# The skip term read along its memory, four low parts moved on VectorE, and input copies put ahead of a high part on ScalarE

**Profiler page.** One profiled execution on the slowest core, in us unless ns is written; L12 is line 12 of the kernel. 1 busy time (PEld: TensorE's weight loads), 2 busy tenths in 40 slices (PEclk: granted clock), 3 DMA queues, 4 the chain that ended last, 5 costly groups with the idle time before them and its releaser, 6 DMA issues.

```text
span 2455.0 us, 24708 instructions
## 1 busy us (share of the span) xinstructions
PE 2123.1 (86%) x9746; PEld 1462.2 (60%) x9746; DVE 1614.1 (66%) x2445; ACT 652.9 (27%) x1029; POOL 688.5 (28%) x531
## 2 busy tenths in 40 slices
PE   9999999999999999999977777777777777777776
PEld 7888888889989989988832222222323322222222
DVE  8767687688999885665977766674445544444445
ACT  4345556434353524442111100000201000000000
POOL 0000000000000000003586545455444544445451
PEclk9999999999999999999999999999999999999999
DMA  6554444547745444567999999999999999999997
GB/s 221 190 187 165 166 167 165 197 161 214 226 149 176 159 166 156 191 241 277 406 421 422 422 421 422 421 421 422 421 422 421 421 422 422 421 422 422 421 422 319
DMA packets 105220, 755.34 MB, mean 308 GB/s; under 512 B 11793, under 2 KB 11793, under 8 KB 13841
## 3 DMA queue, kind: packets, MB, share of 16 engines
q0 software_dynamic: 74736, 544.24, 54.2%
q1 hardware_dynamic: 30080, 209.20, 23.9%
q10 hardware_dynamic: 288, 0.31, 0.0%
HBM read 751.62 MB, written 2.10 MB: 307 GB/s over the span
## 4 chain that ended last, share of the span: by engine, by line
DMA 39%; POOL 4%; PE 4%; DVE 2%; issue 2%; DVEq 0%; ACT 0%; POOLq 0%
DMA slots<-in_peer_v,slots 15%; DMA weight_raw<-in_peer_v,slots 8%; DMA operand<-in_peer_v,slots 6%; DMA rows_high<-in_peer_v,slots 4%; DMA slots<-in_peer_u,slots 4%; PE ps L882 4%; POOL operand L478 1%; DMA rows_high<-in_peer_u,slots 1%; POOL weight_raw L478 1%; POOL slots L478 1%; DMA operand<-in_peer_u,slots 1%; POOL rows_high L478 1%; DVE scan_ws L1810 0%; DVE scan_ws L1808 0%; DVE slots L1811 0%
## 5 line engine op out<-in xcount | busy, mean ns | idle before, releaser
L1336 DVE TENSOR_TENSOR weight_low<-weight_raw,weight_high 128x2048 fp32r<-128x2048 f32 x145 | 331.9, 2290 | 103.8 <-ACT weight_high L902 103.7
L882 PE MATMUL ps<-slots 128*128 128x512 f32 x630 | 292.1, 607 | 102.6 <-DMA slots<-in_peer_v,slots 101.6
L558 PE MATMUL ps<-operand_parts,weight_high 128*128 128x512 f32 x1456 | 354.9, 396 | 3.3 <-DVE slots L1322 1.2
L1277 ACT ACTIVATE slots<-ident,slots 128x128 f32<-128x128 f32 x240 | 88.4, 397 | 859.3 <-PE ps L882 674.4
L882 PE MATMUL ps<-operand,slots 128*128 128x512 f32 x520 | 238.3, 601 | 81.5 <-DMA operand<-in_peer_v,slots 81.5
L558 PEld LDWEIGHTS ps<-operand_parts,weight_high 128*128 128x128 f32 x1456 | 268.8, 188 | 61.1 <-issue 7.5
L882 PE MATMUL ps<-weight_raw,slots 128*128 128x512 f32 x512 | 234.6, 601 | 80.0 <-DMA weight_raw<-in_peer_v,slots 80.0
L902 ACT ACTIVATE weight_high<-weight_raw 128x2048 fp32r<-128x2048 f32 x145 | 276.7, 1908 | 77.7 <-PE ps L561 71.2
L1838 DVE SCALAR_TENSOR_TENSOR slots<-slots,work 128x2048 f32<-128x2048 f32 x78 | 178.8, 2292 | 167.9 <-DMA slots<-in_peer_u,slots 167.7
L882 PEld LDWEIGHTS ps<-slots 128*128 128x128 f32 x630 | 114.6, 191 | 278.8 <-issue 176.4
L1838 DVE SCALAR_TENSOR_TENSOR operand<-operand,work 128x2048 f32<-128x2048 f32 x78 | 178.3, 2292 | 147.8 <-DMA operand<-in_peer_u,slots 147.7
(11 more groups left out here) (261 smaller groups left out, 2820.5 us busy)
## 6 DMA issues: line engine op xcount, KB each, us to landing
weight_raw<-in_w_in SPq DMA_DIRECT2D x120, 1024.0 KB, 4.8
weight_raw<-in_w_out SPq DMA_DIRECT2D x32, 1024.0 KB, 4.8
weight_raw<-in_peer_w_q SPq DMA_DIRECT2D x13, 1024.0 KB, 9.1
weight_raw<-in_conv_w_out SPq DMA_DIRECT2D x8, 1024.0 KB, 5.0
weight_raw<-in_ssm_w_val SPq DMA_DIRECT2D x8, 1024.0 KB, 4.8
weight_raw<-in_ssm_w_gate SPq DMA_DIRECT2D x8, 1024.0 KB, 4.8
weight_high<-in_w_in POOLq DMA_DIRECT2D x7, 1024.0 KB, 8.6
residual_t<-in_x SPq DMA_DIRECT2D x4, 512.0 KB, 6.2
```

Source lines behind the costliest of these rows:

```text
L558: nc.tensor.matmul(out, high[:, k, :], o_parts[:, :, place(k), :], start=(k == order[0]), stop=False)
L882: mm = nc.tensor.matmul(ps_v[:, c, :], diag[:, n % 16, :], rows[b][:, c * 512:(c + 1) * 512], start=False, stop=stop, skip_group_check=True)
L1277: nc.scalar.activation(diag[:, n % 16, :], ident[:, :], ACT.Copy, scale=pick_w[:, g:g + 1]).then_inc(diag_ready, 1)
L1336: v.tensor_tensor(w_low[:, s % NSLAB, :], w_raw[:, s % NSLAB, :], w_high[:, i % NHIGH, :], ALU.subtract).then_inc(w_low_ready, 1)
```

**Starting point.**

| | before |
|---|---|
| time, median of 3 runs | 2455.32 us (2455.14 to 2457.85) |
| the profiled execution | 2456.84 us, span 2455.0 us |
| mean granted TensorE clock | 0.995 of full speed |
| PE (TensorE matmul) busy | 2123.1 us (86%) |
| DVE (VectorE) busy | 1614.1 us (66%) |
| ACT (ScalarE) busy | 652.9 us (27%) |
| DMA share, last half of the span | 0.9 or more in the page's slices, 421 to 422 GB/s in most |

**Computes.**

```
def conformer_conv(a, w_dw, b_dw, ln_g, ln_b, w_pw):
    glu = a[..., :CONV_WIDTH_2] * jax.nn.sigmoid(a[..., CONV_WIDTH_2:])
...
    y = y + b_dw.astype(glu.dtype)
    y = jax.nn.silu(layernorm(y, ln_g, ln_b))
    return y @ w_pw

def s5_ssm(u, a_re, a_im, log_dt, b_re, b_im, c_re, c_im, d_skip, w_val, w_gate):
...
    bu = jnp.einsum('gph,bsgh->bsgp', b_bar, ug.astype(jnp.complex64))
...
    _, states = lax.associative_scan(combine, (a_seq, bu), axis=1)
    y = (jnp.einsum('ghp,bsgp->bsgh', c_re.astype(jnp.float32), jnp.real(states))
         - jnp.einsum('ghp,bsgp->bsgh', c_im.astype(jnp.float32), jnp.imag(states)))
    y = y.reshape(bsz, seq, SSM_WIDTH) + d_skip.astype(jnp.float32) * uf
    z = jax.nn.gelu(y).astype(u.dtype)
    return (z @ w_val) * jax.nn.sigmoid(z @ w_gate)

    gates = jax.nn.sigmoid(gate_in + b_gate[l]).reshape(bsz, seq, N_BRANCHES, D_MODEL)
    merged = gates[:, :, 0, :] * branch_conv + gates[:, :, 1, :] * branch_ssm
```

**Patch.** The skip term's matmul now reads its tokens in memory order and writes its PSUM bank in steps of 16 elements; before, it read in steps of 16 and wrote in order. Four low parts come at other places: that of the second split branch tile inside the second convolution after lag 18, that of the first two gate tiles one lag earlier (after lags 0 and 6), and that of the 28th gate tile inside the scaling of the layer norm, right behind the reciprocal; the three behind it move up one step of the scan, and the last keeps its step. On ScalarE the copies of the state space inputs come ahead of the high part that is made in place; this changes the order in one iteration only, the one for the fourth input tile.

```
--- before.py
+++ after.py
@@ -159,8 +159,8 @@
 
 LN_MEAN, LN_SQUARE, LN_VAR, LN_OUT = 19, 22, 23, 27
 SSM_OUT, SSM_IN, SSM_OUT_CV = 1, 5, 13
-LOW_LAGS = ((1, 7, 13, 19, 25), (3, 7, 12, 16, 20, 25, 29), (4, 9, 13, 17, 22, 26, 30))
-LOW_STEPS = (1, 2, 3, 4, 6, 7, 8, 9, 11, 12, 13, 14, 15)
+LOW_LAGS = ((0, 6, 13, 19, 25), (3, 7, 12, 16, 20, 25, 29), (4, 9, 13, 17, 22, 26, 30))
+LOW_STEPS = (1, 2, 3, 4, 6, 7, 8, 9, 10, 11, 12, 13, 15)
 LAM_AFTER = 14
 
 MAGIC = 12582912.0
@@ -722,8 +722,8 @@
                 for n in range(4):
                     a = 4 * half + n
                     pe.wait_ge(skip_ready, a + 1)
-                    nc.tensor.matmul(ps_bu[n][:, 0:T].rearrange("p (j k) -> p j k", j=CHUNK), skip_diag[:, n, :],
-                                     slot(SSM0 + a).rearrange("p (k j) -> p j k", j=CHUNK), start=True, stop=False, skip_group_check=True)
+                    nc.tensor.matmul(ps_bu[n][:, 0:T].rearrange("p (j k) -> p k j", j=CHUNK), skip_diag[:, n, :],
+                                     slot(SSM0 + a).rearrange("p (k j) -> p k j", j=CHUNK), start=True, stop=False, skip_group_check=True)
                     for c in range(2):
                         for j in range(4):
                             mm = nc.tensor.matmul(ps_bu[n][32 * j:32 * j + 32, 0:T].rearrange("p (j k) -> p j k", j=CHUNK), ct[:, c, a, 32 * j:32 * j + 32],
@@ -1111,11 +1111,11 @@
                     split_high(SPLIT_BRANCH + t - SPLIT_AT + 3)
                 elif t in (SPLIT_AT, SPLIT_AT + 1):
                     split_high(SPLIT_BRANCH + t - SPLIT_AT + 2)
+                if first <= t < first + 4:
+                    ssm_inputs(t - first)
                 if t + 3 in LOW_BY_DMA:
                     split_in_place(LOW_BY_DMA.index(t + 3))
-                if first <= t < first + 4:
-                    ssm_inputs(t - first)
-                elif first + 4 <= t < first + 8:
+                if first + 4 <= t < first + 8:
                     if t == first + 4:
                         act.wait_ge(rstd_ready, 12)
                     skip_matrix(t - first - 4)
@@ -1657,7 +1657,7 @@
                 own.wait()
                 v.tensor_copy(small[:, 41 + half:42 + half], small[:, 0:1]).then_inc(scanned, 1)
 
-            def conv(first, count, low, lags):
+            def conv(first, count, low, lags, base=SPLIT_GATE):
 
                 for n in range(first, first + count):
                     dve.wait_ge(proj_freed, freed(TILE_IN2 + BRANCH.index(("sig", n)) + 1))
@@ -1673,7 +1673,7 @@
                             own.step(v.scalar_tensor_tensor(out=y[:, lag:T], in0=u[:, 0:T - lag], scalar=w, in1=y[:, lag:T],
                                                             op0=ALU.mult, op1=ALU.add))
                     if lag in lags:
-                        split_low(SPLIT_GATE + low + lags.index(lag))
+                        split_low(base + low + lags.index(lag))
                 own.wait()
 
             def centre():
@@ -1688,6 +1688,7 @@
 
                 dve.wait_ge(rooted, 14)
                 v.reciprocal(ln_rstd, sdev[:, 0:T]).then_inc(rstd_ready, 1)
+                split_low(SPLIT_GATE + 19 + LOW_STEPS.index(10))
                 dve.wait_ge(rstd_ready, 14)
                 for n in range(KH):
                     v.scalar_tensor_tensor(out=slot(CONV0 + n), in0=slot(CONV0 + n), scalar=params[:, C_LNG + n:C_LNG + n + 1],
@@ -1701,12 +1702,12 @@
 
             def beside_scan(j):
 
-                if j in LOW_STEPS:
-                    split_low(SPLIT_GATE + 19 + LOW_STEPS.index(j))
-                elif j == 5:
+                if j == 5:
                     centre()
                 elif j == 10:
                     scale_conv()
+                elif j in LOW_STEPS:
+                    split_low(SPLIT_GATE + 19 + LOW_STEPS.index(j))
 
             def gate_values(u):
 
@@ -1725,8 +1726,8 @@
                 operand_low(O_GATE + k + 1, normed_in[:, k, :], k)
             conv(0, 1, 0, ())
             split_low(SPLIT_BRANCH)
-            conv(1, 1, 0, ())
-            for n in range(1, 4):
+            conv(1, 1, 1, (18,), SPLIT_BRANCH)
+            for n in range(2, 4):
                 split_low(SPLIT_BRANCH + n)
             scan(0)
             conv(2, 2, 0, LOW_LAGS[0])
```

**Outcome.** New time over old: 0.9964, so close to no change.

| | before | after |
|---|---|---|
| time, median of 8 runs | 2455.66 us (2455.14 to 2458.10) | 2447.19 us (2446.80 to 2448.73) |
| ratio | | 0.9964, 95% interval 0.9956 to 0.9973 |
| profiled execution: span | 2455.0 us | 2445.3 us |
| TensorE busy | 2123.1 us | 2117.2 us |
| VectorE busy | 1614.1 us | 1613.9 us |

The kernel is 8.47 us (0.36%) faster by the medians. The spans differ by more, 9.7 us. That extra is not the change's: it lies in the first microseconds. These are the first 50 us of each kernel and the stretch from 545 to 925 us (windows: length, then busy us of TensorE, its weight loads, VectorE, ScalarE, GpSimd, then the granted clock, the DMA share and GB/s); first the kernel before, then the one after.

The account below looks back on a forecast made before the run. TensorE was taken to set the pace in this stage. Skip products 4.3 plus waits 4.0 make 8.3 us, less a few tenths for a wait elsewhere: 2455.3 - 8.1 = 2447.2 us, range 2444.0 to 2452.0.

Parts of the forecast that it names:

- TensorE sets the pace, and what it gains is kept: In this stage TensorE waits only three times, for low parts; time taken from it moves everything behind it.
- The skip products, forecast 4.3 us: Eight skip products on TensorE: in-order read saves 0.5 to 0.58 us each, about 4.3 us; strided PSUM write free.
- strongest way to a slower kernel: Strided write costs 0.5 us more per skip product, second scan held up: 2460 us; slower by over 0.2%: chance 0.04.
- The three waits, forecast 4.0 us: TensorE's waits for VectorE's low parts, 1.59, 0.89 and 1.56 us, all counted as removed: 4.0 us.
- Early enough by about one lag: Low parts on VectorE: the three come early enough by about one lag, one scaling or twelve lags.
- The input copies on ScalarE: Ahead of a high part, they start the first scan sooner, keeping the first gates' low parts early; no separate saving.
- The slack of the second scan: Scan ends about 1.6 us before TensorE needs it; TensorE 6.2 us earlier, scan about 5.5; slack shrinks but holds.

**Why the prediction came true, and where its steps did not.**

The forecast was 2447.2 us and the kernel took 2447.19 us. The nearness is partly chance: two terms were off by about 1 us each in opposite directions, two readings of the second scan were wrong and cancelled, and the forecast gain of 8.1 us (measured: 8.47) was counted from 2455.3 us, the median of three runs, where eight runs gave 2455.66.

**The main cause.** TensorE is the engine that sets the pace in the part where the change acts. Most weight tiles there are split into a high and a low part; VectorE makes the low part, and TensorE's low product needs it. The time fell because TensorE was given shorter work (eight skip products, 3.3 us) and no longer comes too early for low parts: at the second split branch tile, at the second gate tile and at the 28th it had waited, 4.0 us by the listed idle time, and it gained 4.9 us. Between the first state space input product and the end of the last output product the kernel took 382.39 us before and 374.14 us after, and the 1530 us behind that stayed the same. With all but the skip product the stretch took 377.45 us (4.94 less than before), and adding the skip product gave 3.31 more.

**TensorE sets the pace, and what it gains is kept: right.** TensorE went from 375.96 to 380.00 busy us out of 380 between 545 and 925 us, and behind the last output product both kernels take the same time (1530.26 and 1530.36 us).

**The skip products, forecast 4.3 us: mechanism right, size wrong, 3.3 us.** The prediction took the strided read as the cause and the strided write as free. A pass went from 607 to 379 ns, which is what the plain float32 passes of 256 columns take here (379 ns, the mean of 1088 in the page's rows), and writing in order too, which puts the skip term at the wrong tokens, changed neither the passes nor the stretch (374.14 us both times). The forecast's strongest way to a slower kernel, a strided write that costs more than the read did, falls with that; of its 2460 us, some 2.8 us for the second scan's wait were never worked out. The size was off since the prediction set a pair's 1.02 us, which holds the whole of its last pass, against 0.44 us, the distance from one matmul of two passes to the next in a long tile. Compared alike, blocks of one skip product and eight output products came every 2.04 us before and every 1.63 us after: 0.41 us each.

The Trainium skill, "SBUF — State Buffer", section "Door 1: The DMA port swizzle", says that SBUF has lines of 16 bytes, that accesses need at least two hits in a line for full speed, and that the stride that comes free is 4 elements for float32; the old read, in steps of 16 elements, agrees with it (607 ns a pass against 379). The Trainium skill, "PSUM — Partial Sum Buffer", section "Specifications (TRN2)", says that any access pattern in PSUM that is not contiguous slows matmuls significantly. By that rule the change would have swapped one cost for another; the traces disagree for this product: 379 ns with the write in steps of 16 elements and 379 ns with it in order. The measurement decides, for float32 passes of this kind.

**The three waits, forecast 4.0 us: all gone, but worth 4.9 us.** The prediction counted the idle time that the trace lists before the low product. A wait costs more: with only the low parts of the 28th to 31st gate tiles put back, the one listed wait is 1.55 us and the stretch 1.81 us longer; with only that of the second split branch tile put back, 1.58 us listed and 1.83 us lost. So about 0.25 us a wait come on top, 0.16 as a later start and 0.10 as a product of 2.18 us in place of 2.08. It is the same for a short wait: 0.27 us listed cost 0.52. With that the three waits make 4.8 us. The last 0.15 us came from the first gate tile, where TensorE before the change was also just too early: no idle time is listed, only a product of 2.17 us shows it.

**"Early enough by about one lag" at the second gate tile: the wrong cause.** The prediction gave the gain there to the low part's move by one lag of the convolution, and to the input copies on ScalarE only that they keep it. Here is this low part on VectorE, before and after:

```profile
669.24 2.29 DVE L1336 TENSOR_TENSOR weight_low<-weight_raw,weight_high 128x2048 fp32r<-128x2048 f32 x1
```
```profile
663.27 2.29 DVE L1336 TENSOR_TENSOR weight_low<-weight_raw,weight_high 128x2048 fp32r<-128x2048 f32 x1
```

Into the stretch these are 126.89 and 122.47 us, 4.42 us earlier. The first scan, which began 3.64 us earlier, gives most of that (1.84 of it since TensorE no longer waits at the second split branch tile, 1.80 by the input copies), and the lag 0.80, two VectorE instructions. TensorE itself comes 1.84 us earlier. After the change the low part is ready at 665.56, 1.45 us before TensorE takes it up at 667.01. With the input copies alone put back behind the high part, the wait is there again (0.27 us): the lag alone is not enough. Without the lag, by my estimate 1.45 - 0.80 = 0.65 us would be left, and no wait. That was not run, and so what the move by one lag is worth is not shown.

**The input copies on ScalarE, counted for nothing in the sum: wrong to leave unpriced.** The prediction said only that an earlier first scan keeps the low parts of the first gate tiles in time, and gave that no number. With their order alone undone the stretch is 1.66 us longer. VectorE then starts its first scan 1.80 us later, and is late at two places: at the second gate tile, which costs 0.52 us, and at the sixth, a tile that did not wait before the change: 0.90 us listed there, 1.16 lost. In the kernel after, the sixth tile's low part is ready just 0.29 us ahead of TensorE. The same place took back 0.4 us of the skip saving when the skip product was changed alone. So the parts do not add: undone one by one four of them cost 3.31, 1.66, 1.83 and 1.81 us, 8.61 together, while the whole is 8.25 with the move by one lag in it.

**The slack of the second scan, "1.6 us, shrinks but holds": the outcome right, two steps wrong.** Before the change the scan ended at 913.07 us, and TensorE started the first block that needs it at 916.67 us. The prediction read this start as that of the second block, and so had a slack of 1.6 us where it was 916.67 - 913.07 = 3.60 us. And it had the scan's end move forward by 5.5 us, since VectorE follows TensorE's tiles; it moved 3.94 us (from 370.72 to 366.78 us into the stretch), while TensorE moved 6.60 (forecast: 6.2). The slack left is 0.94 us. Part of the loss, 0.92 us, is a price of the change itself. The low parts behind the 28th gate tile moved one step of the scan earlier, so that VectorE now comes still earlier for the high part of the 31st gate tile, before ScalarE has made it, and waits 1.70 us; before the change it waited 0.78 us. ScalarE is held up by the eight activations of the convolution branch and a table load on either side, as its timeline after shows:

```profile
837.71 1.91 ACT L902 ACTIVATE weight_high<-weight_raw 128x2048 fp32r<-128x2048 f32 x1
839.63 1.28 ACT L1147 ACT_TABLE_LOAD   x1
840.93 3.31 ACT L1147 ACTIVATE slots<-slots,scan_ws 128x256 f32<-128x256 f32 x8
844.25 1.28 ACT L950 ACT_TABLE_LOAD   x1
845.55 0.48 ACT L950 ACTIVATE slots<-ps,scan_ws 128x256 f32<-128x256 f32 x1
845.92 1.90 ACT L902 ACTIVATE weight_high<-weight_raw 128x2048 fp32r<-128x2048 f32 x1
```

The last line is the high part, done at 847.82, and the low part starts at 847.85. With those low parts one step later again the wait is 0.80 us, and the scan ends 0.80 us earlier in the stretch (its slack is then 3.55 us, mostly because TensorE comes 1.81 us later). The rest of the 1.6 us between the forecast and the measured move is the third wait: VectorE last follows TensorE at the low part of the 27th gate tile, where it is 4.79 us earlier, and what TensorE gains behind that, at the 28th, no longer reaches the scan. That this slack of 0.94 us was enough, I can't claim to have worked out: with the slack that the prediction had and the moves that were measured (6.60 - 3.94 = 2.66 us against 1.6), TensorE would have waited.

**What is not the change's.** The two profiled spans differ by 9.7 us, of which about 1.5 us is the start of the program, with a granted clock of 0.97 against 1.00 in the first 50 us and the first tile 1.56 us later. The runs of one kernel spread over 2 to 4 us, so the stretch, not the span, is what separates parts of 2 us. The gap of 8.47 us between the medians and the 8.25 us of the stretch agree within that spread.

**What to carry to other kernels.**

Where one engine sets the pace and another feeds it by hand-placed work, look not only at the waits that are listed but at every place where the feeder is just in time: a saving on the first engine turns these into waits, and they decide how much of it is kept. Compare durations alike: the distance from one block's start to the next, before and after, and not a lone pair's length against a rate; and add to each listed wait of TensorE what it costs beyond (0.25 us here); a product that takes longer than its likes (2.17 us, not 2.08) can be a loss that no wait lists. When a matmul must permute, let it do so on the write into PSUM and read its moving operand in order, if it is float32 with 256 columns as here; other types and shapes were not measured.

**What the runs showed of the hardware that was not expected.**

- A float32 moving operand of 256 columns read in steps of 16 elements takes 607 ns a pass, in order 379 ns; a PSUM write in steps of 16 elements takes nothing extra (379 ns, and a stretch equal to 0.01 us).
- A wait of TensorE for a semaphore cost 0.25 us more than the idle time listed before the instruction, whatever its length (1.58 us listed, 1.83 lost; 1.55 listed, 1.81 lost; 0.27 listed, 0.52 lost; 0.90 listed, 1.16 lost). A lateness with no idle time listed cost 0.15 us at one tile and 0.38 us at another.
- The same instructions in the first 50 us ran at a mean granted clock of 0.97 in four traces and of 1.00 in the other four. The first projection tile began at 15.18 to 15.52 us in the former, at 13.91 to 14.08 us in three of the latter and at 16.61 us in the fourth, so that the clock is not all that moves the start.
